# Moving the down-projection tiles one chunk later, and computing the second up-projection chunk by eight plain products, in a hybrid encoder layer

### What is the reference?

```python
u = rmsnorm(h, norm1_g)
proj = einsum('bsd,de->bse', u, w_in)         # q, k, v, f
a_out = rmsnorm(attention_group(q, k, v), attn_out_g)
f_out = rmsnorm(fourier_group(f, w_fmix), fourier_out_g)
h = h + einsum('bse,ed->bsd', concatenate([a_out, f_out], -1), w_out)

u2 = rmsnorm(h, norm2_g)                      # d_model 2048
up = einsum('bsd,df->bsf', u2, w_up)          # 2 * 5632 columns
up = depthwise_conv_centred(up, conv_w, conv_b)   # width 3 over positions
gate, val = up[..., :5632], up[..., 5632:]
h = h + einsum('bsf,fd->bsd', silu(gate) * val, w_down)
return rmsnorm(h, final_g)
```

### What does the change do?

Down tiles start one chunk later in every block, the last block's tiles fill chunks 37 to 43, and the first chunk of a block has the same places as the others. Chunk 1 becomes plain like chunk 0. The token sums S1 and S2 are each made in two pieces, the first ahead of the last third of the norm, and all sums stand among the convolutions of chunks 0 and 1. The weight sums of the first seven-product chunk (now chunk 2) move behind them. ScalarE takes a SiLU directly behind its taps. Two of the last four weight buffers change places, and the loads with them. The index of the waits in the seven-product loop counts from chunk 2 by `nth(c)`; one of these hunks is shown cut.

```diff
@@ -224,11 +224,23 @@
 
 PRODUCTS = ("m1", "m6", "m7", "m5", "m2", "m3", "m4")
 QUADS = ("11", "12", "21", "22")
-TAPS = [QUADS] + [("22", "11", "12", "21")] * (NCH - 1)
+NPLAIN = 2
+TAPS = [QUADS] * NPLAIN + [("22", "11", "12", "21")] * (NCH - NPLAIN)
 
 
 def product_value(c, name):
-    return QUADS.index(name) + 1 if c == 0 else 4 + 7 * (c - 1) + PRODUCTS.index(name) + 1
+    if c < NPLAIN:
+        return 4 * c + QUADS.index(name) + 1
+    return 4 * NPLAIN + 7 * (c - NPLAIN) + PRODUCTS.index(name) + 1
+
+
+
+N_SUMS = {"S2": 4, "S4": 5, "S3": 6}
+
+
+def nth(c):
+
+    return c - NPLAIN + 1
 
 
 def tap_value(c, quad):
@@ -241,14 +253,13 @@
 
 def sum_value(c, quad):
 
-    return 3 * (c - 1) + ("22", "12", "21").index(quad) + 1
+    return 3 * (c - NPLAIN) + ("22", "12", "21").index(quad) + 1
 
 
 
 N_DOWN = 32 * (len(BLOCKS) - 1)
 
 DOWN_PLACES = (0, 2, 4, 5, 3)
-FIRST_PLACES = (2, 3, 4, 5, 5)
 
 
 def _down_plan():
@@ -256,10 +267,10 @@
     n = 0
     for b in range(1, len(BLOCKS)):
         c0, size = BLOCKS[b]
-        counts = [4] * size if b < len(BLOCKS) - 1 else [5, 5, 5, 5, 5, 5, 2, 0]
+        counts = [4] * size if b < len(BLOCKS) - 1 else [5, 5, 5, 5, 5, 5, 2]
         for i, count in enumerate(counts):
-            for place in sorted((DOWN_PLACES if i else FIRST_PLACES)[:count]):
-                plan[c0 + i].append((place, n))
+            for place in sorted(DOWN_PLACES[:count]):
+                plan[c0 + 1 + i].append((place, n))
                 n += 1
     assert n == N_DOWN
     return plan
@@ -463,7 +474,7 @@
...
-        last_w = [at(R_SLOT + off, 8192, BF16, "p (j c) -> p j c", c=512) for off in (8192, 32768, 40960, 0)]
+        last_w = [at(R_SLOT + off, 8192, BF16, "p (j c) -> p j c", c=512) for off in (32768, 8192, 40960, 0)]
...
@@ -995,6 +1006,18 @@
             first_quad("21", 1)
             first_quad("22", 1)
 
+            for c in range(1, NPLAIN):
+                e.wait_ge(d_up[c % 2], 16 * (c // 2 + 1))
+                for quad in QUADS:
+                    i, j = int(quad[0]) - 1, int(quad[1]) - 1
+                    e.wait_ge(s_cv, conv_value(c - 1, quad))
+                    for k in range(16):
+                        for h in range(2):
+                            c0 = 514 * i + 256 * h
+                            m = e.matmul(group(QUADS.index(quad))[:, h, :], up_w[c % 2][:, 2 * (k // 8) + j, k % 8, :],
+                                         u2T[:, k, c0:c0 + 258], start=k == 0, stop=k == 15, skip_group_check=True)
+                    m.then_inc(s_m, 1)
+
             def product(g, tokens, weights, first, last):
 
                 for k in range(8):
@@ -1019,45 +1042,45 @@
                                  start=j == 0, stop=j == nch - 1)
                 m.then_inc(s_dn, 1)
 
-            for c in range(1, NCH):
+            for c in range(NPLAIN, NCH):
                 w = up_w[c % 2]
                 e.wait_ge(d_up[c % 2], 16 * (c // 2 + 1))
                 e.wait_ge(s_cv, conv_value(c - 1, "11"))
                 product(0, u_a[0][0], w[:, 0], True, False)
                 for n in down_at(c, 0):
                     down_tile(n)
-                if c == 1:
-                    e.wait_ge(s_ts, 2)
-                    e.wait_ge(s_cv, conv_value(0, "12"))
+                if c == NPLAIN:
+                    e.wait_ge(s_ts, N_SUMS["S2"])
+                    e.wait_ge(s_cv, conv_value(c - 1, "12"))
                 else:
                     e.wait_ge(s_quad, sum_value(c - 1, "12"))
-                e.wait_ge(s_tv, 2 * c)
+                e.wait_ge(s_tv, 2 * nth(c))
                 product(1, S2, T2, True, False)
...
@@ -1328,22 +1351,23 @@
                 e.activation(quad_dst(quad), quad_dst(quad), AF.Silu).then_inc(s_sg, 1)
 
             e.wait_ge(d_small, 80)
-            for quad in QUADS:
-                e.wait_ge(s_m, product_value(0, quad))
-                tap(0, quad)
-            silu(0, "11")
-            silu(0, "21")
-            for c in range(1, NCH):
-                if c > 1:
+            for c in range(NPLAIN):
+                for i in "12":
+                    for quad in (i + "1", i + "2"):
+                        e.wait_ge(s_m, product_value(c, quad))
+                        tap(c, quad)
+                    if (c, i) != (NPLAIN - 1, "2"):
+                        silu(c, i + "1")
+            for c in range(NPLAIN, NCH):
+                if c > NPLAIN:
                     silu(c - 1, "11")
                     e.wait_ge(s_quad, sum_value(c - 1, "21"))
                     tap(c - 1, "21")
                 e.wait_ge(s_m, product_value(c, "m1"))
-                if c > 2:
+                if c > NPLAIN + 1:
                     e.wait_ge(s_cv, conv_value(c - 2, "12"))
                 e.activation(m1s[c % 2], group(0), AF.Copy).then_inc(s_m1, 1)
-                if c > 1:
-                    silu(c - 1, "21")
+                silu(c - 1, "21")
                 e.wait_ge(s_quad, sum_value(c, "22"))
                 tap(c, "22")
                 e.wait_ge(s_m, product_value(c, "m2"))
@@ -1702,20 +1726,32 @@
             def weight_sums(c):
                 w = up_w[c % 2]
                 e.wait_ge(d_up[c % 2], 16 * (c // 2 + 1))
-                if c > 1:
+                if c > NPLAIN:
                     e.wait_ge(s_m, product_value(c - 1, "m5"))
                 e.tensor_tensor(T1, w[:, 1], w[:, 0], ALU.subtract).then_inc(s_tv, 1)
-                e.wait_ge(s_tv, 2 * c - 1)
+                e.wait_ge(s_tv, 2 * nth(c) - 1)
                 e.tensor_tensor(T2, w[:, 3], T1, ALU.subtract).then_inc(s_tv, 1)
                 e.tensor_tensor(w[:, 1], w[:, 3], w[:, 1], ALU.subtract).then_inc(s_tp, 1)
 
             def fourth_sum(c):
-                if c > 1:
+                if c > NPLAIN:
                     e.wait_ge(s_m, product_value(c - 1, "m4"))
-                e.wait_ge(s_tv, 2 * c)
+                e.wait_ge(s_tv, 2 * nth(c))
                 e.tensor_tensor(T4, up_w[c % 2][:, 2], T2, ALU.subtract).then_inc(s_tp, 1)
 
-            weight_sums(1)
+            def token_sum(name, c0, c1):
+
+                a11, a12, a21, a22 = (u_a[i][j][:, :, c0:c1] for i in range(2) for j in range(2))
+                s1, s2, s4 = (t_[:, :, c0:c1] for t_ in (S1, S2, S4))
+                out, a, b, op = {"S1": (s1, a21, a22, ALU.add), "S2": (s2, s1, a11, ALU.subtract),
+                                 "S4": (s4, a12, s2, ALU.subtract), "S3": (a21, a11, a21, ALU.subtract)}[name]
+                e.tensor_tensor(out, a, b, op).then_inc(s_ts, 1)
+
+
+            e.wait_ge(s_u2, U2_VALUE["edges"])
+            token_sum("S1", 0, 172)
+            e.wait_ge(s_ts, 1)
+            token_sum("S2", 0, 172)
             for k in range(16):
                 norm_part(2, k)
@@ -1745,20 +1781,28 @@
                     e.wait_ge(s_dn, n + 1)
                     e.tensor_tensor(hv, ps(6 + n % 2), hv, ALU.add).then_inc(s_dh, 1)
 
-            e.wait_ge(s_u2, U2_VALUE[(2, 15)])
-            e.tensor_tensor(S1, u_a[1][0], u_a[1][1], ALU.add).then_inc(s_ts, 1)
-            e.wait_ge(s_ts, 1)
-            e.tensor_tensor(S2, S1, u_a[0][0], ALU.subtract).then_inc(s_ts, 1)
             conv(0, "11")
             conv(0, "12")
+            e.wait_ge(s_u2, U2_VALUE[(2, 15)])
+            token_sum("S1", 172, 514)
+            e.wait_ge(s_ts, 3)
+            token_sum("S2", 172, 514)
             gated(0, 0)
-            e.wait_ge(s_m, product_value(0, "21"))
-            e.tensor_tensor(S3, u_a[0][0], u_a[1][0], ALU.subtract).then_inc(s_ts, 1)
             conv(0, "21")
             conv(0, "22")
-            e.tensor_tensor(S4, u_a[0][1], S2, ALU.subtract).then_inc(s_ts, 1)
-            for c in range(1, NCH):
-                if c > 1:
+            e.wait_ge(s_ts, N_SUMS["S2"])
+            token_sum("S4", 0, 514)
+            gated(0, 1)
+            conv(1, "11")
+            conv(1, "12")
+            weight_sums(NPLAIN)
+            gated(1, 0)
+            e.wait_ge(s_m, product_value(1, "22"))
+            token_sum("S3", 0, 514)
+            conv(1, "21")
+            conv(1, "22")
+            for c in range(NPLAIN, NCH):
+                if c > NPLAIN:
                     e.wait_ge(s_m, product_value(c - 1, "m4"))
                     e.tensor_tensor(u2s, group(2), u2s, ALU.add).then_inc(s_quad, 1)
                     conv(c - 1, "12")
@@ -1907,21 +1951,22 @@
             e.wait_ge(s_wu, W_UNITS.index((11, 2)) + 1)
             down_load(0)
             down_load(1)
-            e.wait_ge(s_m, product_value(0, "22"))
-            up_load(2)
-            for c in range(1, NCH):
+            for c in range(NPLAIN):
+                e.wait_ge(s_m, product_value(c, "22"))
+                up_load(c + 2)
+            for c in range(NPLAIN, NCH):
                 for load in down_loads_at(c):
                     e.wait_ge(s_dn, 4 * (load - 1))
                     down_load(load)
-                if c + 2 == NCH:
+                if c + 1 == NCH:
```

(36 more changed lines are left out.)

### Where does the old version spend its time?

The page is one execution under the profiler, slowest core; times in us unless marked ns, Lnnn a source line. Parts: engine busy times, 40 slices in busy tenths (PEclk is TensorE's granted clock), DMA queues, the critical chain, the costliest instruction groups (busy, mean ns, idle before and its releaser), DMA issues.

```text
span 1471.7 us, 29170 instructions; the slowest of 8 cores (1462.4 to 1471.7 us)
## 1 busy us (share of the span) xinstructions
PE 1391.2 (95%) x10835; PEld 948.9 (64%) x10835; DVE 1025.8 (70%) x1680; ACT 531.4 (36%) x980; POOL 97.9 (7%) x149
## 2 busy tenths in 40 slices
PE   5899999999999997899989999999999999999996
PEld 2344444576678666777767777677767776666745
DVE  2167467545554468888887777788777777777877
ACT  3267450588872222222222222222222222222244
POOL 1111120000000000000000000000000000000000
PEclk9999999999999999999999999999999999999998
DMA  9986214304128301344443444444434444434436
GB/s 221 179 194 198 64 33 91 58 2 115 31 82 171 66 15 30 59 79 92 75 87 73 75 75 81 87 87 87 87 69 75 75 84 86 87 62 83 86 63 224
DMA packets 45484, 131.99 MB, mean 90 GB/s; under 512 B 4641, under 2 KB 13858, under 8 KB 45218
## 3 DMA queue, kind: packets, MB, share of 16 engines
q0 software_dynamic: 25200, 90.45, 33.8%
q1 hardware_dynamic: 19858, 38.63, 8.4%
q10 hardware_dynamic: 288, 1.05, 0.4%
HBM read 212.16 MB, written 8.39 MB: 150 GB/s over the span
## 4 chain that ended last, share of the span: by engine, by line
PE 76%; DVE 10%; DMA 6%; issue 4%; ACT 2%; DVEq 0%; POOL 0%; ACTq 0%; SPq 0%; POOLq 0%
PE psum L1002 32%; PE psum L1018 17%; PE psum L630 8%; PE psum L960 5%; PE psum L717 4%; PE psum L697 3%; PE psum L1069 3%; DMA arena<-xT_own 3%; DMA arena<-win 2%; PE psum L886 2%; DVE arena L1729 2%; DMA arena<-rope 1%; DVE arena L1732 1%; PE psum L755 1%; DVE arena L1672 1%
## 5 line engine op out<-in xcount | busy, mean ns | idle before, releaser
L1002 PE MATMUL psum<-arena 128*128 128x258 bf16 x4816 | 571.6, 275 | 15.6 <-DVE arena L1773 11.6
L1002 PEld LDWEIGHTS psum<-arena 128*128 128x128 bf16 x4816 | 471.4, 98 | 124.5 <-issue 21.6
L1018 PE MATMUL psum<-arena 128*128 128x512 bf16 x1152 | 276.0, 380 | 13.0 <-DVE arena L1739 10.8
L1323 ACT ACTIVATE arena<-arena 128x512 f32<-128x512 f32 x129 | 104.9, 813 | 460.3 <-DVE arena L1781 228.1
L630 PE MATMUL psum<-arena 128*128 128x512 bf16 (+1 forms) x864 | 192.5, 379 | 1.7 <-DMA arena<-win 1.7
L1018 PEld LDWEIGHTS psum<-arena 128*128 128x128 bf16 x1152 | 112.2, 98 | 118.5 <-issue 16.2
L630 PEld LDWEIGHTS psum<-arena 128*128 128x128 bf16 (+1 forms) x864 | 81.8, 97 | 95.3 <-issue 2.1
L1255 ACT ACTIVATE arena<-psum 128x1024 bf16<-128x1024 f32 x128 | 129.3, 1023 | 20.9 <-PE psum L697 14.9
L1746 DVE TENSOR_TENSOR arena<-psum,arena 128x512 f32<-128x512 f32 x160 | 109.6, 685 | 26.0 <-PE psum L1018 25.7
L1729 DVE SCALAR_TENSOR_TENSOR arena<-arena 128x512 f32<-128x512 f32 x129 | 96.1, 745 | 35.9 <-ACT arena L1323 35.9
L1732 DVE SCALAR_TENSOR_TENSOR arena<-arena 128x512 f32<-128x512 f32 x129 | 96.9, 751 | 14.5 <-DVE arena L1729 1.4
(11 more groups left out here) (168 smaller groups left out, 1380.4 us busy)
## 6 DMA issues: line engine op xcount, KB each, us to landing
arena<-wup POOLq DMA_DIRECT2D x44, 1024.0 KB, 7.6
arena<-wdn POOLq DMA_DIRECT2D x32, 512.0 KB, 8.7
arena<-xT_nat SPq DMA_DIRECT2D x16, 513.0 KB, 11.0
arena<-win POOLq DMA_DIRECT2D x4, 2048.0 KB, 23.2
arena<-xT_oth SPq DMA_DIRECT2D x16, 512.0 KB, 4.9
arena<-wout POOLq DMA_DIRECT2D x4, 2048.0 KB, 21.6
arena<-xT_own SPq DMA_DIRECT2D x14, 513.0 KB, 10.1
arena<-rope SPq DMA_DIRECT2D x34, 128.0 KB, 4.5
```

The lines of the kernel that those rows point to most:

```text
L1002: m = e.matmul(group(g)[:, h, :], weights[:, k, :], tokens[:, k, 256 * h:256 * h + 258], start=first and k == 0, stop=last and k == 7, ski ...
L1018: m = e.matmul(ps(6 + n % 2), w[:, j, c0:c0 + 128], actT[:, act_slot(cbase + j), t0:t0 + 512], start=j == 0, stop=j == nch - 1)
L1323: e.activation(quad_dst(quad), quad_src(c, quad)[:, :, 1:257], AF.Identity, bias=cb[:, ch:ch + 1], scale=cw[:, 3 * ch + 1:3 * ch + 2]).the ...
```

### How fast was the old version?

| what | value |
|---|---|
| measured time, median of 3 | 1477.11 us |
| profiled execution, its own time | 1473.28 us |
| profiled execution, span of its slowest core | 1471.7 us |
| spans of the 8 cores | 1462.4 to 1471.7 us |
| mean granted TensorE clock of the cores | 0.989 to 0.993 of full speed |
| TensorE (PE) busy | 1391.2 us, 95% of the span |
| VectorE (DVE) busy | 1025.8 us, 70% |
| ScalarE (ACT) busy | 531.4 us, 36% |
| chain that ended last | PE 76%, DVE 10%, DMA 6% |

### What happened to the run time?

Change in run time: -1.6%.

The kernel after takes 0.9836 of the time of the kernel before (95% interval 0.9817 to 0.9855), which is 24.2 us less (21.4 to 27.0) and 1452.8 us from 1477.0. It is faster, and by more than the 18 us that were forecast. The forecast's range began at 1453 us, just above the measured value and inside its interval (1450.0 to 1455.6 us). The median of the times as listed, 1453.46 us, includes one execution of 1493.15 us in which one half of the chip ran at a lower clock; the ratio leaves it out. The profiled execution took 1453.34 us, with a span of 1451.4 us and granted clocks of 0.993 to 0.996. Its span is 20.3 us shorter than the 1471.7 us before, and not 24.2: on its slowest core the first plain product started 3.6 us later than on the slowest core before (2.4 us in the mean of the cores), in a part of the kernel that the change does not reach.

The account below looks back on a forecast made before the run. The prediction took TensorE as the MLP's limit wherever down tiles fill its chunks, idle only where VectorE comes late. Gains of 8.5 + 7 + 2.5 = 18 us took 1477.1 to about 1459 us, 8 times in 10 between 1453 and 1466.

Parts of the forecast that it names:

- Block boundaries: At block starts, five waits of first down tiles (10.8 us) go, chunk 4 gains about 2.2 us; net gain about 8.5 us.
- risk of the denser stream: Over the MLP's 850 us, TensorE's clock falls 2.5%, costing about 21 us, ending at 1480; chance of slower 0.02.
- The end: In chunk 43, without tiles, two tiles fill the 2.17 us wait; gain about 2.5 us.
- The start: From chunk 0's last plain matmuls into chunk 2, about 27 us in place of 34.1, a gain of 7.

### Why was the forecast right in direction and too small?

**The cause of the outcome** is that TensorE waits less for VectorE at fixed places of the gated MLP, and that it then runs less of its work at the lower clock. In the mean of the eight traced cores, from the first plain product to the final down projection, TensorE was idle for 12.2 us and not 30.8, which is 18.6 us less. Its busy time fell by 3.7 us with 16 matmuls (1.8 us) more, while its time at the lower granted clock fell from 15.4 to 4.7 us; so about 5.5 us came from the clock, which is also half of the 10.7 us that it ran less at half speed. Together, less the 1.8 us of matmuls added, that is 22.3 us. Moving the down tiles one chunk later, by itself, made the kernel 15.6 us faster (ratio 0.9894, 0.9873 to 0.9915). The plain second chunk with the token sums among the convolutions, by itself, made it 8.4 us faster (0.9943, 0.9925 to 0.996). The product of the two, 0.9838, is the ratio of the whole, 0.9836 (0.9817 to 0.9855), 24.2 us. Forecast were 18 us, with a range from 1453 to 1466 us; 1452.8 came, just below it, with an interval of 1450.0 to 1455.6.

The terms below are measured by the time from chunk to chunk, medians of the eight cores, less what the chunk's matmuls need without a wait (their dense time).

**Block boundaries: right.** The forecast took 10.8 us for the five waits of a block's first down tile, less 2.2 for chunk 4, which becomes a chunk without tiles. The boundaries at chunks 12, 20 and 28 gave 2.4, 2.0 and 1.9 us, that at 36 gave 1.8, and chunks 4 and 5 cost 0.4; chunk 9 gave 0.3. That is 8.0 us, against 8.5. At chunk 12 three cores gained 1.7 to 2.9 us more, by the clock.

**The wait behind two stacked tiles: left out.** This is the first step that failed. The forecast named only those waits of the down tiles that end with a block's last activation. The trace had another, of 2.2 us, at the first tile of chunk 37: two tiles stood in a row at the end of chunk 36, and VectorE's addition freed the accumulator too late. The change puts the same places into every chunk, so this wait goes as well. With one tile of the stack moved to chunk 42 and nothing else changed, chunks 36 and 37 fell from 46.37 to 42.33 us and the kernel by 4.6 us (0.9969, 0.9957 to 0.9981), of which about 2.3 are this wait.

**The clock behind the waits: put at nothing.** This is the second step that failed. The forecast gave a wait no cost beyond its length, and priced a lower clock only as a risk of the denser stream, 21 us on the side of slower. It went the other way: the mean granted clock of the cores rose from 0.989 to 0.993 before to 0.993 to 0.996 after. The forecast said that none of its rows showed a fall, but two of them, from the start of the MLP, did. Sixteen matmuls took 2.71 us, which take 1.96 elsewhere, and 112 took 14.29 us in place of 12.89. In chunk 12 of the kernel before, one core had a granted clock of 0.86 over 24 us, its eight matmuls behind the wait took 3.57 us in place of 1.89, and its chunk 23.5 us in place of 20.7.

**The end: right without the clock.** The forecast counted 2.5 us, little more than the 2.17 us wait of chunk 43. On the two cores of the kernel before whose clock did not fall behind that wait, chunks 42 and 43 took 34.04 us. After the change five more tiles of 1.72 us count in these two chunks, which would make 42.64 us, and 40.11 came, which is 2.5 less. On the other six cores they had taken 35.0 us, since 64 matmuls behind the wait took 8.95 us in place of 7.31. So the term was 3.5 us in the median, and the 1.0 on top is the clock.

**The start: right in the total, wrong in what it was made of.** Forecast were 7 us for a second chunk of plain products, with 1.8 us more matmuls, under which VectorE makes its sums. The stretch from the first plain product to chunk 2's combining addition fell from 51.1 to 43.7 us, 7.5. The forecast expected TensorE to wait about 1 us at chunk 2's third product, and it waited 0.60. But it called 10 us of 34.1 waits. The waits in that stretch of the trace are 0.76, 3.09, 1.51 and 2.18 us, which make 7.5, and the other 2.5 are matmuls at the lower clock: the 112 of the second row here took 14.54 us, against 12.89 elsewhere.

```profile
572.28 3.73 PE L1002 MATMUL psum<-arena 128*128 128x258 bf16 x32 [0.76 <-DVE arena L1732]
...
583.32 14.54 PE L1002 MATMUL psum<-arena 128*128 128x258 bf16 x112 [1.51 <-DVE arena L1773]
```

This is the slowest core of the kernel before over ten microseconds at the start of the MLP (start and end, length, busy us and count of each engine, granted clock, DMA share, GB/s), at a granted clock of 0.66:

```profile
580.00:590.00 10.00, 8.49 (x55) 6.22 (x53) 6.71 (x9) 1.66 (x3) 0.00 (x0) 0.66 0.00 0
```

In the first stretch the clock fell on all eight cores before and on none after. The sums' order alone does not give the gain: the run that moved only them was 1.6 us faster (0.9989, 0.9979 to 0.9999), with a wait of 3.08 us left at the third product of chunk 1.

**The sum** with measured terms is 8.0 + 2.3 + 3.5 + 7.5 = 21.3 us by medians of cores, against 18, and 22.3 by means with chunk 12's clock on three cores. The rest up to 24.2 us is within the interval of the ratio (21.4 to 27.0), and no run here splits it further. A small part may be that a kernel ends with its slowest core: on average this one lay 3.7 us above the median core in 14 executions of the kernel before, and 3.1 us in 3 of the kernel after. What remains stays open.

### What carries over to other kernels?

Where one engine is full in most chunks and idle in a few, write down for each chunk what its work needs without a wait and what it takes. The difference is what moving work can win, and a wait list shows only a part of it: here about 5.5 of 22.3 us were matmuls at a lower clock behind the waits. Take the mark of a chunk from the engine that is full, as one from another engine carries that engine's lag, 1.3 us here in the last chunks. Filler work of fixed places should be even: two tiles in a row cost 2.2 us here, and a chunk without any waited 2.17 us for VectorE. The dependence on the last result of a block was met better a chunk later. And a cheaper algorithm whose preparation loads the busy second engine may be worth giving up for one chunk, here 1.8 us more matmuls for a stretch that was 7.5 us shorter.

### What did the runs show of the hardware?

A wait of TensorE can cost more than its length. Behind waits of the same length, 3.11 and 3.08 us, one core ran the next eight matmuls of 512 columns in 3.57 us and another in 1.89, at granted clocks of 0.86 and 1.00 over the surrounding 24 us. A wait of 2.17 us did it too: behind it 64 matmuls took 8.95 us on one core and 7.31 on another, and it hit six of eight cores. Which cores are hit differs between the traced executions (3, 7, 7 and 8 of 8 behind the wait of chunk 12 in four kernels that have it), and it was none of 8 in the two kernels in which this wait is gone. One traced core can therefore mislead. At the start of the MLP, too, the clock was higher where the stream had fewer waits, here on core 7 over the first chunks of the kernel before, then after:

```profile
554.00:606.00 52.00, 43.89 (x359) 35.41 (x360) 44.59 (x63) 14.11 (x20) 2.12 (x3) 0.93 0.27 42
```

```profile
558.00:602.00 44.00, 41.49 (x364) 35.03 (x365) 38.02 (x55) 13.78 (x19) 1.68 (x3) 1.00 0.33 50
```

TensorE was busy 2.4 us less for 5 matmuls more.
